# Split matrix products with the upper and lower half of the moving operand side by side in SBUF: three passes of 264, 256 and 260 columns instead of three of 260

### Which function is being tuned?

```python
def conv_ffn(x, g_norm, w_in, conv_w, conv_b, w_out):     # D_FF = 2816
    h = rms_norm(x, g_norm)
    hu = causal_depthwise_conv(h @ w_in, conv_w, conv_b)  # width 3
    gate, up = jnp.split(hu, 2, axis=-1)
    return (jax.nn.silu(gate) * up) @ w_out

def chunked_sgu(x, g_norm, w_in, g_v, w_s, b_s, w_out):
    z = jax.nn.gelu(rms_norm(x, g_norm) @ w_in, approximate=False)
    u, v = jnp.split(z, 2, axis=-1)
    v = rms_norm(v, g_v)                                  # then mixed over each chunk of 128 tokens
    return (u * (tril(w_s) @ v + b_s)) @ w_out

x = x + chunked_sgu(x, ...)
x = x + conv_ffn(x, ...)                                  # layer 0
k, v = split(rms_norm(x, g_kv) @ w_kv)                    # shared by the layers that follow
x = x + swa_sink_attention(x, k_band, v_band, ...)
x = x + conv_ffn(x, ...)                                  # layer 1
```

### What does the change do?

The two halves of a moving operand now lie beside each other in one tensor (`h`, `y`, `c`), so that the last 4 columns of the upper half and all of the lower half are one run of columns. For 260 tokens the three passes are: w_hi by upper[256:260] and lower[0:260] (264 columns, to PSUM columns 0 to 263), w_hi by upper[0:256] (256 columns, to 4 to 259), w_lo by upper[0:260] (260 columns, to 4 to 263). For the down-projection, on 258 tokens, they are 260, 256 and 258 columns. The group then stands in PSUM columns 4 to 263, and what upper[256:260] gave by w_hi stands in columns 0 to 3 and is added to its last four columns afterwards: on GpSimd in `zb` for the gMLP and the up-projection (GELU and the first tap wait for it), on VectorE for the residual (one more addition for each of 16 groups), the keys and the values. The factors `r_bc` and the scalings that read PSUM cover 264 columns. The splits of `c` cover 258 columns instead of 260.

```diff
+MAIN = 2 * P
+TAIL = W - MAIN
+WIDE = W + TAIL
-        h_hi = sb("h_hi", [P, KT, W], F32R)
-        h_lo = sb("h_lo", [P, KT, W], F32R)
+        h = sb("h", [P, KT, 2 * W], F32R)
+        h_hi, h_lo = h[:, :, 0:W], h[:, :, W:]
...
-                    m_hi, m_lo = operand(g, k)
-                    to = banks[:, bank_of(g), first_column(g):first_column(g) + columns(g)]
+                    moving, width = operand(g, k), columns(g)
+                    bank = banks[:, bank_of(g), :]
...
-                        nc.tensor.matmul(to, hi, m_hi, start=first, stop=False)
-                        nc.tensor.matmul(to, hi, m_lo, start=False, stop=False)
-                        mm = nc.tensor.matmul(to, lo, m_hi, start=False, stop=last)
+                        tail = width - MAIN
+                        nc.tensor.matmul(bank[:, 0:width + tail], hi, moving[:, MAIN:], start=first, stop=False)
+                        nc.tensor.matmul(bank[:, tail:width], hi, moving[:, 0:MAIN], start=False, stop=False)
+                        mm = nc.tensor.matmul(bank[:, tail:width + tail], lo, moving[:, 0:width], start=False,
+                                              stop=last)
...
+            def add_tail(j, g, slot):
+
+                pool.wait_ge(group_free, g + 1)
+                nc.gpsimd.tensor_tensor(zb[:, slot, 2 + WIDE - TAIL:2 + WIDE], zb[:, slot, 2 + WIDE - TAIL:2 + WIDE],
+                                        zb[:, slot, 2:2 + TAIL], ALU.add).then_inc(tail_added, 1)
...
-                    pool.wait_ge(group_free, g0 + j + 1)
+                    if layer:
+                        pool.wait_ge(group_free, g0 + j + 1)
+                    else:
+                        add_tail(2 * KT + j, g0 + j, j % 3)
+                        pool.wait_ge(tail_added, 2 * KT + j + 1)
...
-                act.wait_ge(group_free, V0 + j + 1)
+                act.wait_ge(tail_added, j + 1)
...
-                nc.vector.tensor_tensor(zb[:, slot, 2:2 + W], banks[:, bank_of(g), 0:W], r_bc[:, :],
+                nc.vector.tensor_tensor(zb[:, slot, 2:2 + WIDE], banks[:, bank_of(g), 0:WIDE], r_bc[:, :],
                                         ALU.mult).then_inc(group_free, 1)
...
-                    nc.vector.tensor_tensor(xT[:, dt, cols], banks[:, bank_of(g), first_column(g):first_column(g) + width],
+                    first = first_column(g)
+                    if width > MAIN:
+                        first = width - MAIN
+                        tail = slice(cols.stop - first, cols.stop)
+                        link(nc.vector.tensor_tensor(xT[:, dt, tail], banks[:, bank_of(g), 0:first], xT[:, dt, tail],
+                                                     ALU.add))
+                    nc.vector.tensor_tensor(xT[:, dt, cols], banks[:, bank_of(g), first:first + width],
                                             xT[:, dt, cols],
                                             ALU.add).then_inc(group_free, 1)
...
             scaled_by_token(K0, kr[:, 0, :])
+            tail_of(K0, kr[:, 0, :], key_added)
```

More of the change, by code:

```diff
@@ L160, in early_goal @@
     return goals[j] if j < len(goals) else split_goal(V0 + j)
+Z0 = (TAIL, 0)
 def first_column(g):
@@ L251, in build @@
         ones_tail = sb("ones_tail", [P, 2], F32)
-        r_bc = sb("r_bc", [P, W], F32)
+        r_bc = sb("r_bc", [P, WIDE], F32)
         acc = sb("acc", [P, 3 * P], F32)
@@ L258, in build @@
         work_at = plan[0]
-        zb = sb("zb", [P, 3, W + 4], F32)
+        zb = sb("zb", [P, 3, WIDE + 4], F32)
         tb = sb("tb", [P, 4, W], F32)
@@ L263, in build @@
         after_work = plan[0]
-        q_hi = sb("q_hi", [P, PAIRS, P], F32R, work_at + 3200)
+        q_hi = sb("q_hi", [P, PAIRS, P], F32R, work_at + 3232)
         q_lo = sb("q_lo", [P, PAIRS, P], F32R)
         big = max(plan[0], after_work)
[L269 to L272, removed]
+        y = sb("y", [P, KT, 2 * W], F32R, big)
+        y_hi, y_lo = y[:, :, 0:W], y[:, :, W:]
+        u_sb = sb("u_sb", [P, KT, 2 * W], F32, big)[:, :, W:]
         v_tok = sb("v_tok", [P, 2, D], F32)
@@ L280, in build @@
         bs = sb("bs", [P, KT, P], F32)
-        c_hi = sb("c_hi", [P, FT, W], F32R, big)
-        c_lo = sb("c_lo", [P, FT, W], F32R)
+        c = sb("c", [P, FT, 2 * (W - F0)], F32R, big)
+        c_hi, c_lo = c[:, :, 0:W - F0], c[:, :, W - F0:]
         c_sb = sb("c_sb", [P, FT, W2], F32, big)
@@ L287, in build @@
         kx = sb("kx", [P, 2, W], F32)
-        kr = sb("kr", [P, 2, W], F32)
+        kr = sb("kr", [P, 2, WIDE], F32)
         ksq = sb("ksq", [P, 2, 3 * P], F32)
         q_roots = sb("q_roots", [P, 3, NH + 1], F32)
-        vr = sb("vr", [P, 2, W], F32)
+        vr = sb("vr", [P, 2, WIDE], F32)
         vk_tok = sb("vk_tok", [P, 3, 2 * P], F32)
@@ L338, in build @@
         sums_read = sem("sums_read")
+        tail_added = sem("tail_added")
         gelu_done = sem("gelu_done")
@@ L363, in build @@
         bias_done = sem("bias_done")
+        key_added = sem("key_added")
+        value_added = sem("value_added")
         ksq_done = sem("ksq_done")
@@ L461, in _ @@
             add_squares(0, W)
-            add_squares(1, W)
+            def add_tail(j, g, slot):
+                pool.wait_ge(group_free, g + 1)
+                nc.gpsimd.tensor_tensor(zb[:, slot, 2 + WIDE - TAIL:2 + WIDE], zb[:, slot, 2 + WIDE - TAIL:2 + WIDE],
+                                        zb[:, slot, 2:2 + TAIL], ALU.add).then_inc(tail_added, 1)
+            for j in range(2):
+                add_tail(j, V0 + j, j % 3)
+            for k in range(1, KT):
+                if k + 1 < KT:
+                    add_tail(k + 1, V0 + k + 1, (k + 1) % 3)
+                pool.wait_ge(sq_done, KT + k + 1)
+                if k > 1:
+                    pool.wait_ge(sq_added, 7 + k - 1)
+                nc.gpsimd.tensor_tensor(acc[:, 0:W], acc[:, 0:W], sqb[:, k % 2, 0:W], ALU.add).then_inc(sq_added, 1)
             pool.wait_ge(ws_landed, 16)
@@ L470, in _ @@
                                     channel_multiplier=0).then_inc(w_last_masked, 1)
+            for j in range(KT, KT + 5):
+                add_tail(j, V0 + j, j % 3)
             pool.wait_ge(last_mixed, 1)
             for g in range(KT):
+                if g >= 2 and g % 2 == 0:
+                    j = KT + 4 + g // 2
+                    add_tail(j, V0 + j, j % 3)
                 if g >= 2:
@@ L484, in taps @@
                     p = layer * FT + j // 2
-                    pool.wait_ge(group_free, g0 + j + 1)
+                    if layer:
[3 more added lines that the diff above has]
+                        pool.wait_ge(tail_added, 2 * KT + j + 1)
+                    z0 = Z0[layer]
                     if p >= 2:
                         pool.wait_ge(prod_done, p - 1)
-                    nc.gpsimd.tensor_scalar(tb[:, j % 4, 0:width], zb[:, j % 3, 2:2 + width],
+                    nc.gpsimd.tensor_scalar(tb[:, j % 4, 0:width], zb[:, j % 3, z0 + 2:z0 + 2 + width],
                                             par[:, c + 2 * 2 * FT:c + 2 * 2 * FT + 1],
@@ L570, in keep_factors @@
                 act.wait_ge(r_full, n + 1)
-                nc.scalar.activation(r_bc[:, q0:W], banks[:, 7, 0:W - q0], ACT.Copy).then_inc(r_done, 1)
+                if q0 == 0:
+                    nc.scalar.activation(r_bc[:, 0:TAIL], banks[:, 7, MAIN:W], ACT.Copy)
+                nc.scalar.activation(r_bc[:, TAIL + q0:], banks[:, 7, 0:W - q0], ACT.Copy).then_inc(r_done, 1)
             every, late = slice(0, W), slice(Q0, W)
@@ L605, in _ @@
                 split_to(early_goal((8, 8, 9, 9, 10), j))
-                act.wait_ge(group_free, V0 + j + 1)
+                act.wait_ge(tail_added, j + 1)
                 if j >= 4:
                     act.wait_ge(vt_full, j - 3)
-                nc.scalar.activation(v_last[:, j, :], zb[:, j % 3, 2 + 2 * P:2 + W], ACT.Gelu).then_inc(v_last_done, 1)
-                nc.scalar.activation(tb[:, j % 4, :], zb[:, j % 3, 2:2 + W], ACT.Gelu).then_inc(gelu_done, 1)
+                nc.scalar.activation(v_last[:, j, :], zb[:, j % 3, 2 + WIDE - TAIL:2 + WIDE],
+                                     ACT.Gelu).then_inc(v_last_done, 1)
+                nc.scalar.activation(tb[:, j % 4, :], zb[:, j % 3, 2 + TAIL:2 + WIDE], ACT.Gelu).then_inc(gelu_done, 1)
                 if j == 0:
@@ L628, in _ @@
                     keep_tokens(KT - 4 + j)
-                act.wait_ge(group_free, U0 + j + 1)
-                nc.scalar.activation(u_sb[:, j, :], zb[:, (KT + j) % 3, 2:2 + W], ACT.Gelu).then_inc(gelu_done, 1)
+                act.wait_ge(tail_added, KT + j + 1)
+                nc.scalar.activation(u_sb[:, j, :], zb[:, (KT + j) % 3, 2 + TAIL:2 + WIDE], ACT.Gelu).then_inc(gelu_done, 1)
                 if j < 2:
@@ L673, in upper_c @@
                     act.wait_ge(prod_done, p + 1)
-                    nc.scalar.activation(c_hi[:, n, 0:width], ab[:, p % 2, 0:width], ACT.Copy).then_inc(c_hi_done, 1)
```

(72 more changed lines are left out.)

### Where does the old version spend its time?

One profiled execution on the slowest core, in us unless ns is written; L12 is line 12 of the kernel. 1 busy time (PEld: TensorE's weight loads), 2 busy tenths in 40 slices (PEclk: granted clock), 3 DMA queues, 4 the chain that ended last, 5 costly groups with the idle time before them and its releaser, 6 DMA issues. The chain is left out here.

```text
span 472.7 us, 9736 instructions; the slowest of 8 cores (470.3 to 472.7 us)
## 1 busy us (share of the span) xinstructions
PE 462.7 (98%) x3932; PEld 454.6 (96%) x3932; DVE 302.1 (64%) x652; ACT 195.4 (41%) x402; POOL 127.9 (27%) x160
## 2 busy tenths in 40 slices
PE   8899999999999999999999999989999999999997
PEld 8799999999999999999999999878899999999997
DVE  3876998669999999999834324673015655654000
ACT  5867757544544444444645235645242010010000
POOL 1424201224444444444011020223023323321000
PEclk9999999999999999999999999998999999999999
DMA  8999545545655555555555554541578999999920
GB/s 212 323 346 333 183 144 191 184 151 187 190 185 181 178 180 182 181 187 177 197 186 185 179 179 155 172 165 46 168 196 244 293 291 292 298 286 307 296 82 17
DMA packets 28268, 96.03 MB, mean 203 GB/s; under 512 B 3136, under 2 KB 5056, under 8 KB 28224
## 3 DMA queue, kind: packets, MB, share of 16 engines
q1 hardware_dynamic: 27936, 95.12, 64.3%
q10 hardware_dynamic: 288, 0.30, 0.3%
HBM read 94.87 MB, written 0.54 MB: 202 GB/s over the span
## 5 line engine op out<-in xcount | busy, mean ns | idle before, releaser
L1279 PE MATMUL banks<-h_hi,w_hi 128*128 128x260 f32 x512 | 147.0, 287 | 2.3 <-DVE w_lo L851 2.1
L1280 PE MATMUL banks<-h_lo,w_hi 128*128 128x260 f32 x512 | 144.5, 282 | 0.0
L1281 PE MATMUL banks<-h_hi,w_lo 128*128 128x260 f32 x512 | 144.5, 282 | 0.0
L851 DVE TENSOR_TENSOR w_lo<-w_raw,w_hi 128x1024 fp32r<-128x1024 f32 (+1 forms) x95 | 115.9, 1241 | 21.6 <-ACT w_hi L549 21.6
L488 POOL TENSOR_SCALAR tb<-zb,par 128x260 f32<-128x260 f32 (+1 forms) x88 | 83.6, 950 | 120.5 <-DVE zb L1061 116.6
L1279 PEld LDWEIGHTS banks<-h_hi,w_hi 128*128 128x128 f32 x512 | 96.3, 188 | 3.3 <-DVE w_lo L851 2.7
L1284 PE MATMUL banks<-hq,w_raw 128*128 128x131 f32 (+1 forms) x832 | 96.9, 277 | 0.0
L1280 PEld LDWEIGHTS banks<-h_lo,w_hi 128*128 128x128 f32 x512 | 96.4, 188 | 0.0
L1281 PEld LDWEIGHTS banks<-h_hi,w_lo 128*128 128x128 f32 x512 | 96.3, 188 | 0.0
L1284 PEld LDWEIGHTS banks<-hq,w_raw 128*128 128x128 f32 x832 | 94.2, 190 | 0.7
L549 ACT ACTIVATE w_hi<-w_raw 128x1024 fp32r<-128x1024 f32 (+1 forms) x95 | 92.1, 1015 | 3.9 <-DMA w_raw<-w_stream 3.8
(11 more groups left out here) (158 smaller groups left out, 494.2 us busy)
## 6 DMA issues: line engine op xcount, KB each, us to landing
w_raw<-w_stream SPq DMA_DIRECT2D x175, 512.0 KB, 3.8
par<-x_t SPq DMA_DIRECT2D x3, 260.0 KB, 10.2
out_t<-par SPq DMA_DIRECT2D x8, 65.5 KB, 3.0
ws<-w_s SPq DMA_DIRECT2D x1, 512.0 KB, 17.4
bs<-b_s SPq DMA_DIRECT2D x1, 512.0 KB, 18.0
w_raw<-w_stream SPq DMA_DIRECT2D x2, 128.0 KB, 3.6
w_raw<-w_stream SPq DMA_DIRECT2D x1, 256.0 KB, 4.7
par<-conv SPq DMA_DIRECT2D x1, 240.0 KB, 17.7
```

The source lines that it names most:

```text
L851: nc.vector.tensor_tensor(w_lo[:, s, part], w_raw[:, s, part], w_hi[:, s, part].bitcast(F32), ALU.subtract).then_inc(lower_dve, 1)
L1279: nc.tensor.matmul(to, hi, m_hi, start=first, stop=False)
L1280: nc.tensor.matmul(to, hi, m_lo, start=False, stop=False)
L1281: mm = nc.tensor.matmul(to, lo, m_hi, start=False, stop=last)
```

### How long did it take before?

| | before |
|---|---|
| time, median of 3 (lowest, highest) | 473.48 us (472.76, 474.51) |
| span of the profiled execution, slowest core | 472.7 us |
| spans of the eight cores | 470.3 to 472.7 us |
| granted TensorE clock, mean of each core | 0.996 to 1.000 |
| TensorE busy | 462.7 us (98%), 3932 matmuls |
| VectorE busy | 302.1 us (64%) |
| ScalarE busy | 195.4 us (41%) |
| GpSimd busy | 127.9 us (27%) |

### What was expected?

The prediction took TensorE's gapless issue rate from about 50 us to the end of the layer-0 down-projection as the bound: 473.5 - 5.2 (cheaper 256-column passes) + 1 (border additions, lost lead) = 469.3 us, range 465.8 to 475.0.

### Faster or slower?

The edit cost 0.70% of the run time.

The changed kernel takes 477.19 us (median of four runs, 476.81 to 477.35) against 473.92 us before (four runs): the ratio is 1.0070, with a 95% interval of 1.0053 to 1.0088. It is slower by 0.7%. The forecast was 469.3 us. (One execution of the kernel before, at 525.2 us with mean clocks of 0.83 to 0.89 on four cores, is left out of every comparison.)

What follows compares the result with a forecast made beforehand.

Steps and rivals of the forecast that it cites:

- TensorE's issue rate sets the time from about 50 us to the end of the first down-projection: From about 50 us to the end of the layer-0 down-projection TensorE issues without a gap, 120 ns per 260-column up-projection pass.
- a 256-column pass costs 110 ns: In split tiles, a full-row 256-column pass costs 110 ns, as read from the logits; 8 ns net saved per tile.
- The term of 5.2 us: Gain from 52 to 278 us: about 630 split tiles at 8 ns net each, 5.2 us in all.
- The rival that the prediction named for the other side: Every full-row pass pays a fixed 12 ns, nothing is saved; VectorE and border additions end it at about 475 us.
- saturated VectorE would absorb its extra work: VectorE, busy all of 140 to 180 us, gets slightly more per group; down-projection slack (5.23 of 20 us) absorbs most.
- a faster TensorE would eat into the weight chunks split ahead: Effect against the gain: faster TensorE uses up weight chunks split ahead; mostly absorbed, lost lead and border additions about 1 us.
- the additions at the borders cost about 1 us: Border additions, together with lost lead, add about 1 us to the kernel time.
- the lost lead: Lead in weight chunks split ahead, eaten by a faster TensorE; priced with the border additions at about 1 us.
- it counted the first 50 us as nothing: No gain counted in the first 50 us, where DMA engines are 0.99 busy and TensorE has gaps.

### Why was the prediction wrong?

The change replaces three TensorE passes of 260 columns per weight tile by passes of 264, 256 and 260 columns, and sums a 4-column piece afterwards. The forecast was 469.3 us; measured were 477.2 us against 473.9 us, 0.7% slower with an interval of 0.53 to 0.88%. The main cause is two things together: the new passes save nothing, because a pass of 256 columns costs within 2 ns of one of 260 and the columns of a tile are 780 as before, and the small additions that they need were put where TensorE waits. With all of the additions left out, the loss shrank from 0.70% to 0.24% (475.3 us). With the additions kept and three passes of 260 columns put back, the time stayed at 477.3 us: the new division neither saves nor costs anything that the time shows.

- **That TensorE's issue rate sets the time from about 50 us to the end of the first down-projection: right.** It was busy 10 of 10 us from 50 to 60 us and 40 of 40 us from 140 to 180 us in both kernels, at about 120 ns a pass.
- **That a 256-column pass costs 110 ns: the step that failed.** The prediction took it from the attention logits, where a step of two matmuls on 256 columns took 0.11 us. Those work on half the rows each, and the two row halves overlap: the two of a step start 10 ns apart, and four of them take 0.33 us (295.84 to 296.17 us), 83 ns each, less than the 107 ns that 256 columns take at 2.4 GHz. So their spacing is not that of one full-row pass, and the prediction's own rows could have told it. With every split pass cut to 256 columns the kernel took 471.4 us, 2.8 us less than before and not 10 us or more, with 118.7 ns a pass in the up-projection against 120.4 ns for 260 columns on the same core. The term of 5.2 us was nothing (630 tiles at 8 ns would have been 5.0 us). The rival that the prediction named for the other side, that each full-row pass pays about 12 ns beyond its columns whatever their number, is what the up-projection shows: 118.7 - 106.7 = 12.0 ns at 256 columns, 120.4 - 108.3 = 12.1 ns at 260. That it would end at about 475 us was 2 us short.
  The Trainium skill, "TensorEngine Tiling (Array Packing)", section "Tiling Modes", lists two tiles of 64 rows by 128 columns and says that different tiles can run matmuls in parallel; the logits' starts in pairs agree. The Trainium skill, "TensorE: Matmul & The Clock Gate", section "Back-to-back issue gap", says that in a stream of weight loads and matmuls the spacing is set by both; a spacing 12 ns above 260 columns at 2.4 GHz fits this, but no run here varied the weight load alone.
- **That saturated VectorE would absorb its extra work: right.** In the up-projection VectorE had been busy throughout (40 of 40 us from 140 to 180 us, before and after), and it did not hold TensorE up. That a faster TensorE would eat into the weight chunks split ahead was not put to the test, as TensorE got no faster. GpSimd's 44 additions there cost nothing either: with and without them that stretch, with the gMLP output ahead of it, takes 151.8 us. The 0.6 us over the 151.2 us of before do not come from these additions; with three passes of 260 columns on the new layout it is 151.4 us, and the down-projection then takes 63.1 us instead of 62.7.
- **That the additions at the borders cost about 1 us: the second term, half of what it was.** Two places measure 1.2 and 0.9 us. The prediction had one price for them together with the lost lead, and no place, and it counted the first 50 us as nothing, which is where the larger one lies. They cost by their position. In the gMLP input stage, which grows from 42.9 to 44.1 us, GpSimd's addition stands in its program behind two masks (1.09 and 1.56 us), GELU waits 2.21 us for it, and TensorE's waits for the token copies grow from 0.9 to 2.0 us. At the keys and values the additions lengthen a chain on which TensorE already waited, and the stretch from the queries to the attention output grows from 41.0 to 41.9 us. Leaving out either group took away its own wait and left the other.
- **What the prediction did not have: a second drop of the clock.** The stages of a core at full clock add up to 2.5 us, the measured loss is 3.3 us. In the profiled execution the slowest core of the changed kernel had a clock of 0.72 from 6 to 12 us and 0.76 from 330 to 336 us; the slowest core before had one such drop (0.77 from 324 to 330 us). Two drops make a mean clock of 0.993, one makes 0.996. In the eight executions of the two kernels with all the additions (the changed one, and the one with three passes of 260 columns), 13 of 64 cores had 0.993, and the slowest core was one of them in six. In 19 executions of kernels without any (the one before, the one with all passes on 256 columns, the changed one without its additions), it was 3 of 152 cores, and the slowest one in three; on one and the same chip it is 7 of 32 cores with the additions against these 3 of 152. So the second drop goes with the additions. On cores without any drop, all on one chip, the mean span was 469.9 us before, 470.2 us with the new passes and no additions, and 472.0 us with the additions and three passes of 260 columns.
- **What stays open.** How the additions bring the second drop was not tried, nor was it found where the 0.6 us from the gMLP output to the down-projection come from; three passes of 260 columns take 0.4 us of it back there and lose 0.4 us in the down-projection.

### What carries over to other kernels?

Before passes are reshaped for a cheaper width, measure that width on passes of the same kind, with all rows, alone and back to back; a step of two row-halved matmuls says nothing about it. When a change moves a small sum to another engine, look at what stands ahead of it in that engine's program and who waits behind it: 4 columns of work cost GpSimd 0.2 to 1.3 us, but behind two masks they held ScalarE for 2.2 us and TensorE for 1.1 us. The same addition, 44 times in a stage where GpSimd has slack and its reader runs behind, cost TensorE nothing, though GpSimd was busy 32.2 of 40 us there instead of 19.3.

### What did the runs show of the hardware?

A full-row split pass costs 119 to 121 ns on the mean at 256 to 264 columns, of which 107 to 110 ns are its columns at 2.4 GHz (an estimate, columns over clock). In the up-projection the cost moves with the columns (118.7 ns at 256, 120.4 ns at 260). In the down-projection it doesn't: 175 tiles (525 passes) take 62.8 us at 258 columns in the layout before, 63.1 us at 258 columns in the side-by-side layout, 63.0 us at 256 columns, and 62.7 us at 260, 256 and 258 columns. What makes up these tenths was not found.

GpSimd's addition on 4 columns takes 0.37 us on the mean (60 of them, 22.1 us) and 0.97 us in the case that TensorE felt; VectorE's take 0.16 us on the residual and the keys and 0.23 us on the values. With one such addition ahead of each, GpSimd's first taps on 260 columns take 1.78 us on the mean; in the kernel before, and in the changed one without the additions, they take 1.34 us. Why a tap gets 0.43 us longer was not tried.

Two matmuls on 256 columns and different halves of the rows start 10 ns apart at the first logits (295.84 us in the kernel before), and the next two 0.11 us behind them.
